# Second heads scale their keys before the second half-scan, squares go ahead of weight splits, the second token pair is loaded in halves, and the first value weights are loaded from ScalarE's queue

## The chip, the cores and the metric

The kernel runs on all 8 cores of one Trainium2 chip. Each core computes 128 of the 1,024 rows of the output and exchanges nothing with the others. The metric is the device time in microseconds of the slowest core. All times are in microseconds (us) unless marked ns.

## The reference

One layer of a hybrid encoder. With DEPTH = 1 the token mixer is stick-breaking attention, and a dense SwiGLU block follows; both sit between RMSNorms.

```python
x: (1, 1024, 1024) float32
hn    = rmsnorm(x, ln_mix_pre)
mixed = stick_breaking_mixer(hn, w_qkv, w_o)      # 16 heads of 64, strictly causal
x     = x + rmsnorm(mixed, ln_mix_post)
hn    = rmsnorm(x, ln_ffn_pre)
x     = x + rmsnorm(swiglu_ffn(hn, w_gu, w_down), ln_ffn_post)   # D_FF = 2816
# the mixer, for each head and each query t, over keys s < t:
z     = q @ k.T / 8
A[t,s] = sigmoid(z[t,s]) * prod_{s<j<t} (1 - sigmoid(z[t,j]))
out   = A @ v
```

## The kernel before

**Data.** Each core takes the tokens up to and including its own 128 rows, reversed and padded with zeros, so that the running product over later keys becomes a product scan from the left. To keep float32 precision every operand of a matmul is split into a rounded part and a remainder, `hi` by ScalarE (an ACTIVATE Copy that writes fp32r) and `lo` by VectorE (input minus `hi`); a product then is three matmuls, hi·hi, hi·lo and lo·hi. Weights come in 512 KB units of 128 x 1,024 (`UNITS`); `split_hi(n)` and `split_lo(n)` split one unit. SyncE's queue (SP) loads the units in the order in which they are used, and waits where a buffer (`raw_of`) is not free yet.

**No scheduler.** Each engine's program is written out by hand; the engines meet at semaphores only. An engine works strictly in its own written order, so a wait of one instruction holds up everything behind it on that engine.

**Stage 1, values and queries.** The tokens come as four pairs of 128-row slices of x transposed (`load_x(i, ...)`, 1 MB a pair; pair 0 in two halves of 512 KB, each half being 512 tokens of both slices of the pair). `tokens_high(i)` on ScalarE multiplies a piece by the norm's gain and rounds it; `tokens_low(i)` on VectorE makes the remainder. `values_high(j)`, `values_low(j)` split halves of the two value units, `square(kt)` on ScalarE squares slice kt and `add_square(kt)` on VectorE adds it to a running sum that later gives the norm. TensorE runs `first_values(kt)` (24 matmuls of 256 columns: 8 token tiles by three) and `q_unit(kt)` (6 matmuls of 512 columns). `x_steps(kt, t)` says how many pieces must be split before tile t of slice kt may start. The query units go through few slots (`Q_SLOTS = [2, 3, 0, 2, 3, 2, 0, 1]`): `split_hi` of unit q5 may write slot 2 only when TensorE has used q3. After the eighth slice TensorE sums the squares over the partitions (L971), VectorE adds the epsilon (L709), GpSimd takes the inverse root (L619), and the rest of the queries and the first keys follow.

**Stage 2, attention.** Sixteen heads `e`, two to a pair `p` (h = 0 is the first, h = 1 the second head of the pair), four to a quarter. During head e TensorE computes half h of the keys of the *next* pair (`k_tiles(p + 1, h, ...)`), the scores of head e (`scores`, L1002 and L1003), transposes the weights of head e - 1 (`weights_transpose`, L1016) and multiplies them by the values (`weigh_values`, L1028). VectorE runs the two half-scans (`scan(e, 0)`, `scan(e, 1)`, L750), scales the next keys (`k_scale`, L679), multiplies the scan into the sigmoids (`weigh`, L755), makes the remainders of the keys (`k_low`, L734) and of the transposed weights (`weights_low`, L741), and adds up the heads (`head_sum`, L763 to L768). ScalarE takes the sigmoids and the `hi` parts (`k_high`, L503, between `k_scale` and `k_low`). At the end of a quarter TensorE computes the next quarter's values (`v_tile`), whose banks are those that `k_scale` reads. `scores(e)` of the next pair waits for `k_low`; `weights_transpose(e)` waits for `weigh(e)` (`a_done`); `v_tile(q, 1)` waits for the `k_scale` of the quarter's last head; `out_project(0)` after head 13 waits for the last one.

**Stage 3, feed-forward.** After the mixer's norm (x2), the tokens are transposed and split (`hT2_hi`, `hT2_lo`), and `first_gate_up` runs while ScalarE squares x2 (`junk2`, L567), VectorE adds the halves (`mean_of_halves`, L640) and GpSimd takes the inverse root (L612). Then eleven chunks `f` of 256 hidden columns: `gate_up(f)` of four units, sigmoid on ScalarE (`sg`), `gated` and `hid` on VectorE, `hidden_transpose(f)`, `down(f)` of two units. ScalarE and VectorE split six units a chunk around these operations, three right after `sg` or `hid`, three after `hidT_hi` or `hidT_lo`.

## Time and profile before

| what | us |
|---|---|
| median of 3 runs | 380.13 (380.0 to 382.03) |
| the profiled execution's own time | 380.14 |
| its span, slowest core (core 5) | 378.3 |
| spans of the 8 cores | 377.4 to 378.3 |
| TensorE busy | 360.2 (95% of the span) |
| VectorE busy | 292.6 (77%) |
| ScalarE busy | 207.5 (55%) |
| GpSimd busy | 11.7 (3%) |

The profiled execution is one execution, recorded on every core; the page shows the slowest. Its time is 1.84 us more than that core's span, which lies around the span. An engine that is busy 77% of the time can still be the one that others wait for: the waits, by stage, tell it.

### The profile page before, as it was taken

To read this page: it belongs to the slowest core of one execution; us is meant where nothing else is said; L and a number is where in the kernel's file an instruction comes from. 1 tells how busy PE (TensorE), PEld (TensorE's weight loads), DVE (VectorE), ACT (ScalarE), POOL (GpSimd) and SP (SyncE) were. 2 spreads that over 40 slices of the span, in tenths; PEclk is the share of its full clock that TensorE was granted. 3 is DMA by queue.
4 is the path that set the end of the run, shared out by engine and by line. 5 is a ranking of instruction groups with operands and counts; after the bars stand their busy time and mean duration, and the time that the engine had idled before them with its cause. 6 is when DMAs were issued, how large, how long until landed. Compare 5 with 4: busy or idle time off the path is not lost.

```text
span 378.3 us, 5352 instructions; the slowest of 8 cores (377.4 to 378.3 us)
## 1 busy us (share of the span) xinstructions
PE 360.2 (95%) x2055; PEld 304.9 (81%) x2055; DVE 292.6 (77%) x430; ACT 207.5 (55%) x316; POOL 11.7 (3%) x20
## 2 busy tenths in 40 slices
PE   7799999989999999999999999999989899999993
PEld 3788988878999878999878999866668688888882
DVE  1789477799961799861798851789879999999973
ACT  3877374855241665241665231554579666777751
POOL 4000202000000000000000000000010000000000
PEclk9999999999999999999999999999999999999999
DMA  6994551112021011021011010789999999999901
GB/s 193 311 299 165 181 133 57 44 28 96 0 61 52 29 45 41 0 67 47 30 39 45 0 57 0 232 268 317 288 336 352 339 327 311 343 345 348 301 10 55
DMA packets 19609, 58.54 MB, mean 155 GB/s; under 512 B 1920, under 2 KB 6272, under 8 KB 19584
## 3 DMA queue, kind: packets, MB, share of 16 engines
q1 hardware_dynamic: 19296, 57.68, 47.0%
q10 hardware_dynamic: 288, 0.53, 0.5%
q8 instruction: 16, 0.26, 0.3%
q14 instruction: 9, 0.07, 0.1%
HBM read 57.68 MB, written 0.52 MB: 154 GB/s over the span
## 4 chain that ended last, share of the span: by engine, by line
PE 50%; issue 25%; DVE 13%; DMA 4%; ACT 4%; SPq 3%; POOL 1%; POOLq 0%; DVEq 0%; ACTq 0%
PE bank L885 13%; PE bank L887 13%; PE bank L886 13%; DMA raw<-in_units 4%; DVE stay L750 4%; PE bank L1016 3%; DVE AT L741 2%; PE bank L1028 2%; DVE kk L734 2%; PE bank L1002 2%; SPq L377 2%; PE bank L1003 1%; ACT kk L503 1%; ACT w_hi L417 1%; ACT AT L518 1%
## 5 line engine op out<-in xcount | busy, mean ns | idle before, releaser
L885 PE MATMUL bank<-w_hi,hnT_hi 128*128 128x256 f32 (+1 forms) x208 | 61.2, 294 | 1.9 <-DVE w_lo L634 1.4
L886 PE MATMUL bank<-w_lo,hnT_hi 128*128 128x256 f32 (+1 forms) x208 | 60.6, 291 | 0.0
L887 PE MATMUL bank<-w_hi,hnT_lo 128*128 128x256 f32 (+1 forms) x208 | 60.6, 291 | 0.0
L885 PE MATMUL bank<-hnT_hi,w_hi 128*128 128x512 f32 x128 | 51.0, 398 | 0.0
L634 DVE TENSOR_TENSOR w_lo_f<-raw_f,w_hi 128x1024 fp32r<-128x1024 f32 x42 | 49.1, 1219 | 1.6 <-ACT w_hi L417 1.6
L750 DVE TENSOR_TENSOR_SCAN stay<-stay,diag_one 128x512 f32<-128x512 f32 x32 | 40.0, 1251 | 13.0 <-ACT A L511 11.8
L887 PE MATMUL bank<-hnT_hi,w_lo 128*128 128x512 f32 x128 | 50.1, 391 | 0.0
L886 PE MATMUL bank<-hnT_lo,w_hi 128*128 128x512 f32 x128 | 49.9, 390 | 0.0
L503 ACT ACTIVATE kk<-k_tmp 64x512 fp32r<-64x512 f32 x32 | 20.2, 632 | 41.5 <-DVE k_tmp L679 41.2
L417 ACT ACTIVATE w_hi<-raw_f 128x1024 fp32r<-128x1024 f32 x42 | 41.7, 1054 | 1.0 <-PE bank L887 0.9
L885 PEld LDWEIGHTS bank<-w_hi,hnT_hi 128*128 128x128 f32 x208 | 39.8, 191 | 3.1 <-DVE w_lo L634 1.8
L417 ACT ACTIVATE w_hi<-raw 128x1024 fp32r<-128x1024 f32 x34 | 35.2, 1058 | 10.9 <-PE bank L887 7.3
L887 PEld LDWEIGHTS bank<-w_hi,hnT_lo 128*128 128x128 f32 x208 | 39.8, 191 | 0.7
L886 PEld LDWEIGHTS bank<-w_lo,hnT_hi 128*128 128x128 f32 x208 | 39.8, 191 | 0.6
L671 DVE SCALAR_TENSOR_TENSOR V<-bank,rstd,V 128x128 fp32r<-128x128 f32 x64 | 18.4, 345 | 24.7 <-ACT V L445 24.6
L445 ACT ACTIVATE V<-bank,rstd 128x256 fp32r<-128x256 f32 x32 | 14.2, 477 | 38.5 <-PE bank L887 28.9
L1133 PE MATMUL bank<-w_hi,hT_hi 128*128 128x512 f32 x80 | 32.3, 404 | 0.9 <-DVE w_lo_f L634 0.9
L634 DVE TENSOR_TENSOR w_lo<-raw,w_hi 128x1024 fp32r<-128x1024 f32 x22 | 26.8, 1220 | 5.3 <-ACT w_hi L417 5.2
L509 ACT ACTIVATE stay<-bank 128x512 f32<-128x512 f32 x32 | 19.4, 606 | 16.1 <-PE bank L1003 15.9
L887 PEld LDWEIGHTS bank<-hnT_hi,w_lo 128*128 128x128 f32 x128 | 24.0, 188 | 5.2
L885 PEld LDWEIGHTS bank<-hnT_hi,w_hi 128*128 128x128 f32 x128 | 24.1, 188 | 4.5 <-DVE w_lo L634 0.2
L886 PEld LDWEIGHTS bank<-hnT_lo,w_hi 128*128 128x128 f32 x128 | 24.1, 188 | 4.3
(123 smaller groups left out, 712.8 us busy)
## 6 DMA issues: line engine op xcount, KB each, us to landing
raw_f<-in_units SPq DMA_DIRECT2D x42, 512.0 KB, 13.4
raw<-in_units SPq DMA_DIRECT2D x39, 512.0 KB, 5.3
raw_e<-in_units SPq DMA_DIRECT2D x14, 512.0 KB, 14.9
x_in<-in_xT SPq DMA_DIRECT2D x3, 1024.0 KB, 14.5
x_in<-in_xT SPq DMA_DIRECT2D x2, 512.0 KB, 6.2
raw_h<-in_units SPq DMA_DIRECT2D x2, 512.0 KB, 6.9
raw<-in_units SPq DMA_DIRECT2D x2, 256.0 KB, 6.3
g_post<-in_mix_post SPq DMA_DIRECT2D x1, 512.0 KB, 4.4
```

The source lines that it names most:

```text
L417: nc.scalar.activation(w_hi(n), raw_at(n), ACT.Copy).then_inc(w_hi_ready, 1)
L445: nc.scalar.activation(v_parts(t)[0], v_bank(q, t), ACT.Copy, scale=rstd[:, t:t + 1]).then_inc(v_hi, 1)
L503: copy = nc.scalar.activation(kk[OWN[h], p % 2, h, cols(c)], k_tmp[OWN[h], c, :], ACT.Copy)
L509: nc.scalar.activation(stay[:, e % 2, 1 + c * HALF:1 + (c + 1) * HALF], ZB[c][:, :], ACT.Sigmoid, scale=-Z_SCALE)
L634: nc.vector.tensor_tensor(w_lo(n), raw_at(n), w_hi(n).bitcast(F32), ALU.subtract).then_inc(w_lo_ready, 1)
L671: low = nc.vector.scalar_tensor_tensor(out=lo[:, r], in0=v_bank(q, t)[:, r], scalar=rstd[:, t:t + 1], in1=hi[:, r].bitcast(F32), op0=ALU.m ...
L750: nc.vector.tensor_tensor_scan(run, run, diag_one[:, cols(c)], so_far, ALU.mult, ALU.add).then_inc(scan_done, 1)
L885: nc.tensor.matmul(dst, a_hi_, b_hi, start=start, stop=False)
L886: nc.tensor.matmul(dst, a_hi_, b_lo, start=False, stop=False)
L887: return nc.tensor.matmul(dst, a_lo_, b_hi, start=False, stop=stop)
L1016: mm = nc.tensor.transpose(TB[b][:, i * P:(i + 1) * P], A[:, e % 2, k * P:(k + 1) * P], ident[:, :])
L1133: mm = nc.tensor.matmul(GUB[f % 2][:, :], tok[:, kt, :], w[:, cols(i)], start=first, stop=last)
```

## The change

Five edits in the order of the work.

1. In stage 1 the second token pair is loaded in two halves too, each with a semaphore of its own, and TensorE takes slices 0 to 3 pair by pair and half by half (slice 0 tokens 0 to 511, slice 1 tokens 0 to 511, slice 0 the rest, slice 1 the rest). The pieces are twelve instead of ten.
2. The first half of the first value unit is loaded by ScalarE's queue, behind the gain.
3. Each query unit is used one slice later: q0 after slice 4 instead of slice 3, and q3 after the sum of squares.
4. In attention, VectorE in each second head of a pair scales the next keys before the head's remaining scans, and makes their remainder before the weighing instead of after it.
5. In the feed-forward block the squares of x2 and the mean stand after one unit's split instead of three (ScalarE) or ahead of two splits (VectorE), one unit less is split ahead of chunk 0, and in chunk 0 two units stand before the transposed hidden's parts and four behind it.

```diff
@@ load order, SyncE @@
             load_x(0, slice(0, NT // 2), x_pair[0])
-            sp.dma_start(raw[:, 0, v_cols(0)], units[0, :, v_cols(0)]).then_inc(v_first, 16)
-            load_x(0, slice(NT // 2, NT), x_late)
+            load_x(0, slice(NT // 2, NT), x_late[0])
             sp.dma_start(raw[:, 0, v_cols(1)], units[0, :, v_cols(1)]).then_inc(raw_in[0], 16)
-            load_x(1, every, x_pair[1])
+            load_x(1, slice(0, NT // 2), x_pair[1])
+            load_x(1, slice(NT // 2, NT), x_late[1])
@@ ScalarE @@
             act.dma_start(gain[:, :], g_mix_pre).then_inc(gain_in, 16)
+            act.dma_start(raw[:, 0, v_cols(0)], units[0, :, v_cols(0)]).then_inc(v_first, 16)
...
             square(0)
-            square(1)
             tokens_high(4)
             tokens_high(5)
+            square(1)
+            tokens_high(6)
+            tokens_high(7)
             square(2)
...
-            for n in range(FFN0 + 4, FFN0 + 7):
-                split_hi(n)
+            split_hi(FFN0 + 4)
             for c in range(2):
                 act.wait_ge(x2_done, c + 1)
...
-            split_hi(FFN0 + 7)
-            n = FFN0 + 8
+            for n in range(FFN0 + 5, FFN0 + 7):
+                split_hi(n)
+            n = FFN0 + 7
...
-                for m in range(n, min(n + 3, end)):
+                near, far = (2, 6) if f == 0 else (3, 6)
+                for m in range(n, min(n + near, end)):
                     split_hi(m)
@@ VectorE, attention (h = 1 is the second head of a pair) @@
                 if e % QUARTER:
                     weights_low(e - 1)
+                if h:
+                    k_scale(p + 1, h)
                 if not h or e == 1:
                     scan(e, 0)
                 scan(e, 1)
-                k_scale(p + 1, h)
-                weigh(e)
                 if h:
                     k_low(p + 1, h)
+                else:
+                    k_scale(p + 1, h)
+                weigh(e)
@@ VectorE, feed-forward @@
-            n = FFN0 + 6
+            split_lo(FFN0 + 4)
             mean_of_halves(NORM_X2, 1)
-            split_lo(FFN0 + 4)
             split_lo(FFN0 + 5)
+            split_lo(FFN0 + 6)
+            n = FFN0 + 7
...
-                later = n + (6 if f else 8)
+                n = min(n + far, end)
@@ TensorE @@
-            for kt in range(KT):
+            for pair in range(2):
+                for half in (range(0, 4), range(4, NT)):
+                    for kt in range(2 * pair, 2 * pair + 2):
+                        first_values(kt, half)
+            for kt in range(4, KT):
                 first_values(kt)
-                if 3 <= kt < KT - 1:
-                    q_unit(kt - 3)
+                if kt < KT - 1:
+                    q_unit(kt - 4)
...
-            for kt in range(4, KT):
+            for kt in range(3, KT):
                 q_unit(kt)
```

VectorE's program in head 1, the second head of pair 0, before: the remainders of head 0's weights (AT), two half-scans (stay), the scaling of the next keys (k_tmp), the weighing (A), the keys' remainder (kk), a unit's split (w_lo), the head's sum.

```order
L741 TENSOR_TENSOR AT<-bank,AT 128x4x128 [waits a_hi] x2
L750 SCALAR_TENSOR_TENSOR stay<-stay,diag_one 128x512 [waits sig_done]
L750 SCALAR_TENSOR_TENSOR stay<-stay,diag_one 128x512 [waits scan_done,sig_done]
L679 TENSOR_TENSOR k_tmp<-bank,rstd_b 128x512 [waits k_full]
L755 TENSOR_TENSOR A<-A,stay 128x1024 [waits scan_done]
L734 TENSOR_TENSOR kk<-k_tmp,kk 64x512 [waits k_hi]
L734 TENSOR_TENSOR kk<-k_tmp,kk 64x512
L634 TENSOR_TENSOR w_lo<-raw,w_hi 128x1024 [waits w_hi_ready]
```

The same place of VectorE's program now.

```order
L747 TENSOR_TENSOR AT<-bank,AT 128x4x128 [waits a_hi] x2
L683 TENSOR_TENSOR k_tmp<-bank,rstd_b 128x512 [waits k_full]
L756 SCALAR_TENSOR_TENSOR stay<-stay,diag_one 128x512 [waits sig_done]
L756 SCALAR_TENSOR_TENSOR stay<-stay,diag_one 128x512 [waits scan_done,sig_done]
L740 TENSOR_TENSOR kk<-k_tmp,kk 64x512 [waits k_hi]
L740 TENSOR_TENSOR kk<-k_tmp,kk 64x512
L761 TENSOR_TENSOR A<-A,stay 128x1024 [waits scan_done]
L638 TENSOR_TENSOR w_lo<-raw,w_hi 128x1024 [waits w_hi_ready]
```

The scaling has moved up by two scans in head 1 (by one scan in the later second heads, whose first scan stands ahead of AT), and the weighing has moved down behind the keys' remainder.

VectorE's program at the entry of the feed-forward block, before: splits of units 2 and 3 (w_lo_f), the remainder of the transposed tokens (hT_lo), the mean (ms), the splits of units 4 and 5, then chunk 0.

```order
L634 TENSOR_TENSOR w_lo_f<-raw_f,w_hi 128x1024 [waits w_hi_ready] x2
L839 TENSOR_TENSOR hT_lo<-bank,hT_hi 128x512 [waits m_hi] x2
L640 TENSOR_SCALAR ms<-ss 128x1 [waits sq_done]
L634 TENSOR_TENSOR w_lo_f<-raw_f,w_hi 128x1024 [waits w_hi_ready] x2
L851 SCALAR_TENSOR_TENSOR gated<-bank,rstd,sg 128x256 [waits sg_done,rstd_done]
L856 SCALAR_TENSOR_TENSOR hid<-bank,rstd,gated 128x256 [waits gated_done]
L634 TENSOR_TENSOR w_lo_f<-raw_f,w_hi 128x1024 [waits w_hi_ready] x3
L861 TENSOR_TENSOR hidT_lo<-bank,hidT_hi 128x256 [waits h_hi]
```

The same place of VectorE's program now.

```order
L638 TENSOR_TENSOR w_lo_f<-raw_f,w_hi 128x1024 [waits w_hi_ready] x2
L848 TENSOR_TENSOR hT_lo<-bank,hT_hi 128x512 [waits m_hi] x2
L638 TENSOR_TENSOR w_lo_f<-raw_f,w_hi 128x1024 [waits w_hi_ready]
L644 TENSOR_SCALAR ms<-ss 128x1 [waits sq_done]
L638 TENSOR_TENSOR w_lo_f<-raw_f,w_hi 128x1024 [waits w_hi_ready] x2
L861 SCALAR_TENSOR_TENSOR gated<-bank,rstd,sg 128x256 [waits sg_done,rstd_done]
L866 SCALAR_TENSOR_TENSOR hid<-bank,rstd,gated 128x256 [waits gated_done]
L638 TENSOR_TENSOR w_lo_f<-raw_f,w_hi 128x1024 [waits w_hi_ready] x2
L872 TENSOR_TENSOR hidT_lo<-bank,hidT_hi 128x256 [waits h_hi]
```

Unit 4's split has moved ahead of the mean, unit 6's has come ahead of chunk 0, and two splits instead of three stand ahead of hidT_lo.

## Rows read from the trace of the kernel before

**Rows 1.** TensorE's waits: line, releaser, us in total, times, longest.
```profile
PE bank L922 <- DVE hnT_lo L654: 2.4, 2, 2.1
PE bank L1002 <- DVE kk L734: 2.4, 3, 1.2
PE bank L885 <- DVE w_lo L634: 1.4, 2, 0.9
PE bank L1133 <- DVE w_lo_f L634: 0.9, 1, 0.9
PE bank L1143 <- DVE hid L856: 0.7, 1, 0.7
PE bank L885 <- DVE hidT_lo L861: 0.5, 1, 0.5
```

**Rows 2.** ScalarE's timeline, stage 1: start, us, operation, idle before and releaser.
```profile
14.54 2.19 ACT L429 ACTIVATE hnT_hi<-x_in,gain 128x1024 fp32r<-128x1024 f32 x2 [1.20 <-DMA x_in<-in_xT]
19.83 1.16 ACT L429 ACTIVATE hnT_hi<-x_in,gain 128x1024 fp32r<-128x1024 f32 x1 [0.16 <-DMA x_in<-in_xT]
39.34 2.01 ACT L417 ACTIVATE w_hi<-raw 128x1024 fp32r<-128x1024 f32 x2 [3.81 <-PE bank L887]
```

**Rows 3.** VectorE's timeline, stage 1.
```profile
19.26 1.29 DVE L647 TENSOR_TENSOR w_lo<-raw,w_hi 128x512 fp32r<-128x512 f32 x2
21.59 1.28 DVE L654 SCALAR_TENSOR_TENSOR hnT_lo<-x_in,gain,hnT_hi 128x1024 fp32r<-128x1024 f32 x1
```

**Rows 4.** TensorE's timeline, stage 1.
```profile
24.06 0.50 PE L885 MATMUL bank<-w_hi,hnT_hi 128*128 128x512 f32 x1 [0.92 <-DVE w_lo L634]
29.07 0.50 PE L885 MATMUL bank<-w_hi,hnT_hi 128*128 128x512 f32 x1 [0.48 <-DVE w_lo L634]
41.95 1.84 PE L971 MATMUL bank<-one,sq_sum 128*128 128x1 f32 x16
```

**Rows 5.** Core 7: its span, and the start of its sum of squares on TensorE.
```profile
core 7: 378.0 us, clock 0.997
...
41.18 1.84 PE L971 MATMUL bank<-one,sq_sum 128*128 128x1 f32 x16
```

**Rows 6.** VectorE's timeline, head 1 and the start of head 2.
```profile
76.23 2.60 DVE L750 TENSOR_TENSOR_SCAN stay<-stay,diag_one 128x512 f32<-128x512 f32 x2
78.75 0.67 DVE L679 TENSOR_TENSOR k_tmp<-bank,rstd_b 128x512 f32<-128x512 f32 x1
80.75 1.39 DVE L734 TENSOR_TENSOR kk<-k_tmp,kk 64x512 fp32r<-64x512 f32 x2 [0.21 <-ACT kk L503]
84.79 1.29 DVE L741 TENSOR_TENSOR AT<-bank,AT 128x512 fp32r<-128x512 f32 x2 [0.23 <-ACT AT L518]
```

**Rows 7.** TensorE's timeline, end of the first quarter.
```profile
98.44 0.38 PE L885 MATMUL bank<-w_hi,hnT_hi 128*128 128x256 f32 x1 [0.48 <-DVE k_tmp L679]
101.41 1.04 PE L1016 MATMUL bank<-ident,A 128*128 128x128 f32 x8
```

**Rows 8.** TensorE and VectorE, heads 13 and 14.
```profile
251.12 1.09 PE L1016 MATMUL bank<-ident,A 128*128 128x128 f32 x8
...
251.27 1.39 DVE L734 TENSOR_TENSOR kk<-k_tmp,kk 64x512 fp32r<-64x512 f32 x2 [0.20 <-ACT kk L503]
```

**Rows 9.** ScalarE, VectorE, TensorE at the feed-forward block's entry; VectorE in a later chunk.
```profile
277.14 2.94 ACT L417 ACTIVATE w_hi<-raw_f 128x1024 fp32r<-128x1024 f32 x3
...
281.55 0.21 DVE L640 TENSOR_SCALAR ms<-ss 128x1 f32<-128x1 f32 x1 [2.18 <-ACT junk L567]
...
282.95 0.50 PE L1133 MATMUL bank<-w_hi,hT_hi 128*128 128x512 f32 x1 [0.86 <-DVE w_lo_f L634]
...
331.71 3.50 DVE L634 TENSOR_TENSOR w_lo_f<-raw_f,w_hi 128x1024 fp32r<-128x1024 f32 x3 [0.28 <-ACT w_hi L417]
```

**Rows 10.** Core 2, windows: busy us (instructions) by engine, granted clock, DMA.
```profile
7.50:9.30 1.80, 0.01 (x1) 0.00 (x0) 1.09 (x2) 0.63 (x1) 0.00 (x0) 1.00 0.77 224
10.50:12.00 1.50, 1.50 (x9) 1.50 (x9) 1.50 (x3) 1.50 (x4) 0.00 (x0) 0.50 1.01 344
```

More of the change, by code:

```diff
@@ L202, in encoder_rows @@
         x_pair = [sem(f"x_pair{i}") for i in range(KT // 2)]
-        x_late = sem("x_late")
+        x_late = [sem(f"x_late{i}") for i in range(2)]
         table_ready = sem("table_ready")
@@ L320, in x_piece @@
         def x_piece(i):
-            kt, toks = (i // 2, slice(i % 2 * HALF, (i % 2 + 1) * HALF)) if i < 4 else (i - 2, slice(0, SEQ))
+            pair, j = divmod(i, 4)
+            kt, toks = (2 * pair + j % 2, cols(j // 2)) if i < 8 else (i - 4, slice(0, SEQ))
             tiles = slice(toks.start // P, toks.stop // P)
@@ L326, in x_arrived @@
         def x_arrived(i):
-            kt = x_piece(i)[0]
-            return (x_late if i < 4 and i % 2 else x_pair[kt // 2]), 16
+            pair = x_piece(i)[0] // 2
+            return (x_late[pair] if i < 8 and i % 4 >= 2 else x_pair[pair]), 16
         def x_steps(kt, t):
-            return 2 * kt + t // 4 + 1 if kt < 2 else kt + 3
+            return 4 * (kt // 2) + t // 4 * 2 + kt % 2 + 1 if kt < 4 else kt + 5
         def v_cols(j):
@@ L586, in _ @@
                 nc.scalar.activation(hidT_hi[:, f % 2, :, :], four(TB[f % 2][:, 0:CHUNK]), ACT.Copy).then_inc(h_hi, 1)
-                for m in range(min(n + 3, end), min(n + 6, end)):
+                for m in range(min(n + near, end), min(n + far, end)):
                     split_hi(m)
-                n = min(n + 6, end)
+                n = min(n + far, end)
             for c in range(2):
@@ L686, in _ @@
             values_low(1)
-            add_square(1)
             tokens_low(4)
             tokens_low(5)
+            add_square(1)
+            tokens_low(6)
+            tokens_low(7)
             add_square(2)
@@ L857, in _ @@
                                                in1=gated[:, f % 2, :], op0=ALU.mult, op1=ALU.mult).then_inc(hid_done, 1)
-                for m in range(n, min(n + 3, end)):
+                near, far = (2, 6) if f == 0 else (3, 6)
+                for m in range(n, min(n + near, end)):
                     split_lo(m)
@@ L862, in _ @@
                                         hidT_hi[:, f % 2, :, :].bitcast(F32), ALU.subtract).then_inc(h_lo, 1)
-                later = n + (6 if f else 8)
-                for m in range(min(n + 3, end), min(later, end)):
+                for m in range(min(n + near, end), min(n + far, end)):
                     split_lo(m)
-                n = min(later, end)
+                n = min(n + far, end)
             dve.wait_ge(gain_out_in, 16)
@@ L909, in v_tile, with first_values @@
                 mm.then_inc(v_full, 1)
-            def first_values(kt):
+            def first_values(kt, tiles=range(NT)):
                 u, i = divmod(kt, VKT)
@@ L917, in first_values @@
                 w = slice(i * VW, (i + 1) * VW)
-                for t in range(NT):
+                for t in tiles:
                     if t % 4 == 0:
```

22 lines of the change are left out of this document (11 added, 11 removed).

## The prediction

> **What bounds the kernel now.** The profiled execution took 380.14 us (span 378.3, so 1.84 lies around it), the median of the runs is 380.13; the sum below is made against 380.14 and holds for the median as well. First I read the busy shares: TensorE is busy for 360.2 of 378.3 us, so its work, which the change leaves as it is, is the floor, and only the 18.1 us in which it stands idle can be won. Some of them lie ahead of its first and behind its last instruction, and no edit touches these. Then the waits of TensorE [rows 1]: what is left is a dozen short stalls, and the releaser is VectorE each time. They lie in three places. In stage 1 TensorE waits for the tokens' remainders (2.4) and for query units' remainders (1.4, [rows 1, 4]). In attention it waits three times for the keys' remainders (2.4, longest 1.2) and once, 0.48, for a bank that the key scaling empties [rows 1, 7]. At the entry of the feed-forward block it waits 0.9 + 0.7 + 0.5 [rows 1]. The windows show no other resource at its limit there: ScalarE never waits for a weight transfer after stage 1. Between stalls TensorE sets the pace, so a stall that goes is worth its full length, unless what was queued behind the moved work is late next. I go through the stages in that way.
>
> **Stage 1: halves, the value weights' queue, later queries. 0.8 us.** TensorE's pace: from 29.07 to 41.95 it did three slices and three query units, 4.29 a pair [rows 4]; with 24 matmuls of 256 columns against 6 of 512 I take 2.9 for a slice and 1.4 for a query unit. Slices 0 to 3 start near 8.4 and need 11.5, so they can end near 20 if tokens are there. The second pair lands whole at 14.54 [rows 2]; its first half then lands near 12.5 (half of 1 MB at the rate of that stretch is 2.1 us), so slices 2 and 3 no longer start at 17.15 but follow slices 0 and 1 almost at once: the 2.1 stall goes. What is late next is slice 4: the third pair lands at 19.83, ScalarE rounds for 1.16 [rows 2], VectorE's remainder takes 1.28 [rows 3] and by then has its adds behind it (it ends them near 20.7), so slice 4 starts at 22.4. The stall has moved there, up to 2.4 us long, and with it all of what lies ahead is hidden, the moved 256 KB load too.
> Before, five slices and q0 were done when q1 began at 29.07. Now they are done at 22.4 + 2.9 + 1.4 = 26.7, and q1 is needed only after slice 5, so its 0.48 wait goes too: 2.3 us ahead on this core. Then one part is given back. Unit q5 is split only when TensorE has used q3; ScalarE waited for exactly that at 39.34 [rows 2]. With q3 behind the sum of squares, only q4 (1.4) covers the rounding (about 1.06), the remainder (1.2) and two hand-offs (0.2) of q5: a new stall of 1.05. Net 1.25 on core 5. It was late, though: on core 7 (span 378.0) the sum of squares began at 41.18 instead of 41.95 [rows 5], so it had q1 at 28.3 where the new order gives 26.7; it wins 1.6 - 1.05 = 0.5. The slowest core after is max(378.3 - 1.25, 378.0 - 0.5) = 377.5, so this stage gives 0.8. Bounds: 1.6 if the third pair lands as much earlier as one 256 KB piece is long (0.8) because that piece went through the other queue; -0.3 if slice 4's tokens come 1.1 later, since two token queues interleave and VectorE's adds come later.
> The two queues: no row shows two large loads on both queues at once, and the total up to slice 4 is the same, so I take no gain and no loss.
>
> **Attention: scaling first, weighing last, in second heads. 1.65 us.** In head 1 VectorE ran two scans (2.6), then scaled (0.6), weighed (1.2) and made the keys' remainder, which began at 80.75 and released the scores at 82.20 [rows 6]. Now the scaling starts at 76.3, ScalarE's rounding (1.27) is hidden behind the scans, and the remainder runs from 79.4 to 80.8: scores start without the 1.2 stall. What is late next is VectorE itself: its work in this stretch is the same, its only idle pieces are 0.21 and 0.23 [rows 6], so the weights' remainders of head 1 come at 84.4 instead of 84.79 and TensorE gets back 0.6 of the 1.2, standing about 0.6 at the weighing of the values. In head 3 the scaling before the scan takes away the 0.48 at 98.44 [rows 7]. But the weighing comes 1.4 later (the remainder of the keys), near 100.65, and the transposes, which were reached at 101.41 [rows 7] and would now be reached near 100.2, wait 0.45 for it. Quarter one: 101.41 - 100.65 = 0.76.
> Heads 5 and 9 are alike: the two other stalls of the 2.4 [rows 1], 0.59 and 0.56, go whole; the weighing ends some 1.4 later but the transposes are reached 1.7 after that. In heads 7 and 11 the transposes had 2.1 us of room, and 0.6 is left.
> Head 13 loses. Its transposes start at 251.12 when the weighing has just been done [rows 8]; now the remainder of the keys, 1.39, stands ahead of the weighing, which ends at 252.5. The transposes and scores of head 14 come 1 us later, but VectorE still has the head's sum (1.25) to do, so head 14's scan starts only 0.25 later. -0.25. In sum 0.76 + 0.59 + 0.56 - 0.25 = 1.66. Bounds: 2.9, all the stalls of this stage; 0, if the late weighing takes back in the first quarter and head 13 what the others give.
>
> **Feed-forward. 2.2 us.** Before, ScalarE split three units (2.94) ahead of the squares, VectorE stood 2.18 for them before the mean, and unit 4's remainder came behind the mean: TensorE waited 0.86 at 282.95 [rows 9]. Now unit 4's rounding ends at 278.1, its remainder runs 279.3 to 280.5 in VectorE's former idle time, and is there when TensorE asks at 282.1. The squares end at 279.65, the mean at 280.7, the inverse root well before the first sigmoid, which waits for TensorE in any case. Then hid of chunk 0 is ready near 284.0 (needed at 285.0), units 6 and 7 at 283.0 and 285.1 (needed 285.1 and 286.5), hid of chunk 1 at 292.2 (needed 293.7) since four splits instead of five stand ahead of it: the 0.7 goes; hidT_lo of chunk 1 at 296.0 (needed 296.8): the 0.5 goes. 0.86 + 0.74 + 0.54 = 2.1, and adding up the new times gives 2.3 at the start of down(1); I take 2.2. Later chunks: VectorE's slack is 0.28 a chunk [rows 9], small but never negative, and transfers have not been waited for. Bounds: 2.3 and 0.9, the latter if only the first stall goes.
>
> **The sum.** 0.8 + 1.65 + 2.2 = 4.65; 380.14 - 4.65 = 375.5.
>
> **Rivals.**
> A. TensorE's clock falls in the new, longer stall ahead of slice 4. Core 2 stood idle for 1.8 us behind its warm-up and was then granted 0.50, the 1.2 GHz level, through the whole window to 12.0 [rows 10]; core 5 idled 2.1 us at slice 2 [rows 1] and kept full clock. Against it: the stall is 2.4 us at most, after a long busy stretch. Price: some 3.2 us at half speed (an estimate, twice the length of the window shown), 1.6 lost, on the path since TensorE sets the pace behind it: 377.1. One such core is enough.
> The Trainium skill (TensorE: Matmul & The Clock Gate, HAM oscillation) says that a gap in the matmuls can put the array back to half clock until it has been busy again; by it the sum would be 377.1 on a core whose gap is long enough, and without it 375.5. Core 2's rows agree with that rule, core 5's 2.1 us without a fall show that such a gap need not do it.
> B. Attention gives nothing: VectorE is saturated in the first quarter, and the late weighings cost at heads 1, 3, 11 and 13 what heads 5 and 9 give. For it: 0.44 us of idle time only [rows 6]; against it: the room counted at heads 5, 7, 9. 375.5 + 1.65 = 377.15.
> C. In the feed-forward block the stalls move instead of going: chunk 0's four far splits come late for chunk 2's units. 375.5 + 1.3 = 376.8. Two or three of A, B, C together end at 378.4 to 380.
> D. Slower than before, by one mechanism: the weighing of each of the seven second heads, 1.39 later plus a wait for ScalarE's rounding in front of the keys' remainder (0.21 before, [rows 6]), holds up the transposes each time. If none had room, 7 x 1.6 = 11.2 would be added and the 2.9 of stalls won: 380.14 - 0.8 - 2.2 - 2.9 + 11.2 = 385.4. It decides from 0.85 us a head on; I count 0.45 at head 3, 1.4 at head 13 with most of it hidden, and none at the others.
>
> **How the numbers follow.** Chances: forecast 0.52, A 0.14, B 0.12, C 0.08, combinations 0.08, D 0.06. The forecast's own range is 374.5 to 376.5. The range that holds 8 in 10 must take in A, B and C whole (376.8 to 377.15) and, on the low side, the upper bounds of stages 1 and 2 in part (0.8 + 1.25 less): 373.8 to 377.9. About 0.5%, 1.9 us, is what a measurement of this kernel can tell from no change, so faster is below 378.2: forecast, A, B, C, 0.86; same, the combinations, 0.08; slower 0.06.
>
> **What would show it.** Right: TensorE's waits list a single stall of 1 to 2.9 us at slice 4 (hnT_lo) and one near 1 us at q5 (w_lo); none at 82 and none at the later scores (kk); small new ones released by A (the weighing) at the transposes of heads 3 and 13; no wait between 282 and 372 in the feed-forward block. The granted clock stays 1.00 in the windows from 20 to 30 us on all cores. Wrong: a granted clock of 0.5 behind the stall (A), waits for A at most second heads (B, D), w_lo_f or hidT_lo in the waits past 285 (C), or slices 2 and 3 still waiting for tokens.

## The result, and the profile after

The changed kernel takes 378.74 us (median of 14 runs, 376.38 to 393.16), the kernel before 380.1 (14 runs, same chip). The ratio is 0.9955, 95% interval 0.9937 to 0.9974: faster by 0.45%, 1.7 us, where 4.65 were forecast. The time lies 0.8 us above the forecast's range.

In some executions of any of these kernels pairs of cores are granted 0.81 of full clock over a hundred microseconds and more; such executions, where they stand out from a kernel's others, are left out of its ratio, and where they were nearly all of them, no ratio is given and only cores whose mean granted clock is above 0.98 are read.

Spans of the profiled execution (379.34 us), core by core:

```profile
core 0: 374.8 us, clock 0.994
core 1: 372.8 us, clock 0.997
core 2: 373.7 us, clock 0.992
core 3: 374.0 us, clock 0.993
core 4: 377.5 us, clock 0.989
core 5: 373.1 us, clock 0.997
core 6: 374.4 us, clock 0.994
core 7: 376.5 us, clock 0.988
```

Before, the eight lay between 377.4 and 378.3. Now they lie between 372.8 and 377.5, and span and clock go together: the cores at 0.997 are 5 us below before, as the sum of the prediction has it (378.3 - 4.65 = 373.65), the cores at 0.988 and 0.989 are at 376.5 and 377.5. The time is that of the slowest of eight. That holds beyond this one execution: in 12 of the 13 executions that the ratio rests on, the slowest core has a mean clock of 0.983 to 0.989, and in the one where it has 0.993 the kernel took 376.38 us. So two questions stand: are the terms of the sum right, and what holds up single cores?

TensorE's waits on the slowest core (line, releaser, us in total, times, longest), to be held against [rows 1]:

```profile
PE bank L1030 <- DVE A L761: 2.5, 2, 2.1
PE bank L932 <- DVE w_lo L651: 2.1, 1, 2.1
PE bank L932 <- DVE hnT_lo L658: 1.9, 1, 1.9
PE bank L895 <- DVE w_lo L638: 1.1, 1, 1.1
PE bank L1042 <- DVE AT L747: 0.6, 2, 0.4
PE bank L1107 <- DVE x2g L843: 0.5, 2, 0.3
```

The waits for kk, w_lo_f, hid and hidT_lo are gone on all eight cores. New and long are three: 2.1 at the transposes of head 13 (L1030, A), 2.1 ahead of the first real matmul (L932, w_lo; 0 to 1.9 before), 1.1 at q5 (L895). The 1.9 at hnT_lo is the stall ahead of slice 4. The first two and this one show in TensorE's timeline with what lies ahead of them; first ScalarE's first rounding on cores 4 and 7, then TensorE on core 4:

```profile
8.70 0.63 ACT L424 ACTIVATE w_hi<-raw 128x512 fp32r<-128x512 f32 x1 [3.30 <-DMA raw<-in_units]
...
10.09 0.63 ACT L424 ACTIVATE w_hi<-raw 128x512 fp32r<-128x512 f32 x1 [4.72 <-DMA raw<-in_units]
...
10.11 0.39 PE L932 MATMUL bank<-w_hi,hnT_hi 128*128 128x256 f32 x1 [2.14 <-DVE w_lo L651]
25.43 0.36 PE L932 MATMUL bank<-w_hi,hnT_hi 128*128 128x256 f32 x1 [1.86 <-DVE hnT_lo L658]
...
252.35 1.31 PE L1030 MATMUL bank<-ident,A 128*128 128x128 f32 x8 [2.12 <-DVE A L761]
```

The value weights on ScalarE's queue let ScalarE begin at 7.64 to 10.09; before it was 6.75 to 7.96. And the clock: the windows (busy us of TensorE, weight loads, VectorE, ScalarE, GpSimd, then TensorE's granted clock, DMA share, GB/s) of core 4 and then of core 1:

```profile
12.00:15.00 3.00, 3.00 (x17) 2.87 (x17) 1.20 (x2) 1.95 (x4) 0.00 (x0) 0.64 1.04 363
254.00:256.00 2.00, 2.00 (x5) 1.22 (x4) 1.35 (x3) 1.74 (x4) 0.00 (x0) 0.50 0.98 307
...
12.00:15.00 3.00, 3.00 (x27) 3.00 (x26) 2.22 (x4) 3.00 (x5) 0.00 (x0) 1.00 1.01 356
...
252.00:254.00 2.00, 2.00 (x12) 1.47 (x11) 1.72 (x2) 1.12 (x3) 0.00 (x0) 1.00 0.94 328
```

Both cores stood idle in both places (core 4 for 2.14 and 2.12 us, core 1 for 1.78 and 2.12). Core 4 was then granted half clock, 1.2 GHz, each time, and core 1 kept 2.4 GHz. Behind head 13 cores 0, 3, 4, 6 and 7 fell, behind the warm-up cores 2, 4 and 7.

**Three stretches.** Two instructions that stand once in the program cut each core's span: the sum of squares on TensorE, and the first transposes of the feed-forward input x2g. Core 0 of before, then cores 1 and 4 of the changed kernel:

```profile
41.33 1.84 PE L971 MATMUL bank<-one,sq_sum 128*128 128x1 f32 x16
...
273.84 0.66 PE L1093 MATMUL bank<-ident,x2g 128*128 128x128 f32 x4 [0.23 <-DVE x2g L834]
```

```profile
38.11 1.84 PE L985 MATMUL bank<-one,sq_sum 128*128 128x1 f32 x16
...
272.19 0.66 PE L1107 MATMUL bank<-ident,x2g 128*128 128x128 f32 x4 [0.23 <-DVE x2g L843]
...
41.16 1.84 PE L985 MATMUL bank<-one,sq_sum 128*128 128x1 f32 x16
...
276.83 0.66 PE L1107 MATMUL bank<-ident,x2g 128*128 128x128 f32 x4 [0.23 <-DVE x2g L843]
```

| | start to sum of squares | to x2g | to the end |
|---|---|---|---|
| before, 8 cores | 40.65 to 41.95 | 232.50 to 232.62 | 103.73 to 104.23 |
| changed, clock kept | 37.52 to 38.37 (5 cores) | 234.06 to 234.12 (3 cores) | 100.61 to 101.05 (8 cores) |
| changed, clock fell | 38.59, 40.26, 41.16 | 235.60 to 235.71 (5 cores) | none ahead of the last matmuls |

The middle stretch is the same on every core to 0.1 us, so a single trace measures an edit there. A fall at head 13 is worth 235.7 - 234.1 = 1.6 us. The middle stretch of the changed kernel holds q3 and the wait at q5, which before lay ahead of it; experiment 2 gives their size.

In the first stretch a fall does not always lie on the path, and it doesn't on the slowest core. The second half of core 4's first token pair reached ScalarE only at 13.05, and slice 4's rounding began 2.8 us later than on core 5. ScalarE on core 4, then on core 5:

```profile
13.05 1.34 ACT L430 ACTIVATE hnT_hi<-x_in,gain 128x512 fp32r<-128x512 f32 x2 [3.10 <-DMA x_in<-in_xT]
22.36 1.14 ACT L430 ACTIVATE hnT_hi<-x_in,gain 128x1024 fp32r<-128x1024 f32 x1
...
19.57 1.13 ACT L430 ACTIVATE hnT_hi<-x_in,gain 128x1024 fp32r<-128x1024 f32 x1
```

TensorE on core 4, half clock behind the warm-up and all, still stood idle for 1.86 us ahead of slice 4. So what core 4 loses in this stretch comes from its late tokens, whose cause no run shows. On cores 2 and 7, which fell too, no stall is left ahead of slice 4: there the fall is on the path.

### The profile page after: what moved, and what is told of

It reads as the page before. It is cut to its first block, busy times and chain, and to the rows that moved or that the text cites. A ratio compares the mean times of both kernels' runs of the same rounds, so it can differ in the third digit from the quotient of the medians.

```text
span 377.5 us, 5359 instructions; the slowest of 8 cores (372.8 to 377.5 us)
## 1 busy us (share of the span) xinstructions
PE 360.2 (95%) x2055; PEld 307.5 (81%) x2055; DVE 293.4 (78%) x432; ACT 207.4 (55%) x318; POOL 11.8 (3%) x20
## 4 chain that ended last, share of the span: by engine, by line
PE 55%; issue 25%; DVE 13%; DMA 3%; ACT 2%; POOL 1%; POOLq 0%; DVEq 0%; SPq 0%; ACTq 0%
PE bank L895 13%; PE bank L897 13%; PE bank L896 13%; PE bank L1030 3%; DMA x_in<-in_xT 3%; PE bank L1042 3%; PE bank L1054 2%; PE bank L1016 2%; PE bank L1017 2%; DVE stay L756 2%; DVE AT L747 1%; DVE kk L740 1%; DVE w_lo_f L638 1%; DVE A L761 1%; PE bank L932 1%
## 5 line engine op out<-in xcount | busy, mean ns | idle before, releaser
L895 PE MATMUL bank<-w_hi,hnT_hi 128*128 128x256 f32 (+1 forms) x208 | 61.0, 293 | 1.1 <-DVE w_lo L638 1.1
L895 PE MATMUL bank<-hnT_hi,w_hi 128*128 128x512 f32 x128 | 50.9, 398 | 0.0
L895 PEld LDWEIGHTS bank<-w_hi,hnT_hi 128*128 128x128 f32 x208 | 39.8, 191 | 2.1 <-DVE w_lo L638 1.5
L522 ACT ACTIVATE AT<-bank 128x512 fp32r<-128x512 f32 x32 | 17.7, 607 | 21.6 <-PE bank L1030 21.6
L895 PEld LDWEIGHTS bank<-hnT_hi,w_hi 128*128 128x128 f32 x128 | 24.1, 188 | 4.5 <-DVE w_lo L638 0.2
```

The lines of the kernel that those rows point to most:

```text
L522: nc.scalar.activation(AT[:, 4 * b:4 * b + 4, 0, :], four(TB[b][:, :]), ACT.Copy).then_inc(a_hi, 1)
L895: nc.tensor.matmul(dst, a_hi_, b_hi, start=start, stop=False)
```

## The experiments

They ran in five groups on four chips (experiments 1 to 4; 5; 6 and 7; 8; 9); within a group all kernels share one chip and its runs of the kernel before. On the chips of the first two groups every kernel, the one before too (388.84 and 386.9 us), shows a lower mean clock, and the traces there 0.81 over much of the feed-forward block, so the last stretch is compared only on the other chips.

**1. Edit 4 alone (attention).** The kernel before, with the attention part of the change:

```diff
+                if h:
+                    k_scale(p + 1, h)
                 if not h or e == 1:
                     scan(e, 0)
                 scan(e, 1)
-                k_scale(p + 1, h)
-                weigh(e)
                 if h:
                     k_low(p + 1, h)
+                else:
+                    k_scale(p + 1, h)
+                weigh(e)
```

> The kernel before with edit 4 alone (attention). Clock theory: TensorE's waits at the keys' remainders (1.23, 0.59, 0.56) go, a wait of about 2.1 us appears at the transposes of head 13, and behind it the granted clock falls to 0.5 on some cores; a core without a fall has a span near 376.0 (1.65 below 377.6), a core with one near 377.7, and the slowest of eight usually has one: time 379.3 to 380.3, no gain against 380.1. Rival, the forecast's own reading (the wait at head 13 costs only what VectorE's chain does not hide, no clock in it): all cores near 376.0, time 378.5.

Measured: 388.5 us, ratio 0.9987 (0.9971 to 1.0003). The middle stretch is 231.23 to 231.31 on the three cores that kept their clock and 232.84 to 232.95 on the five that fell at head 13 (before 232.55). The edit gives 1.28 us, not 1.65, and a core that falls has lost 0.3 by it. The stall of 2.1 is there with the attention part alone.

**2. Edits 1 to 3 alone (stage 1).** The changed kernel with attention and feed-forward block of before.

> The kernel before with edits 1 to 3 alone (halves, value weights on ScalarE's queue, later queries). Clock theory: the value weights come later, TensorE idles 1.3 to 4 us behind its warm-up, the clock falls to 0.5 on some cores behind that gap; undisturbed cores 376.5 to 377.1, cores with a fall 378 to 380, time 379.5 to 381. Rival, the forecast's reading: all cores 376.8 to 377.5, time 379.3.

Measured: 390.7 us, ratio 1.0042 (1.0024 to 1.006): slower, but on cores 6 and 7 alone. Their median spans are 388.6 and 388.9, those of the kernel before 386.6 and 386.7; on the other six cores the medians differ by 0.6 at most. The trace shows core 6 at 0.81 from 18 to 38 us (third number from the end):

```profile
18.00:38.00 20.00, 20.00 (x136) 19.29 (x135) 18.16 (x17) 14.25 (x15) 0.00 (x0) 0.81 0.78 228
```

So the slower time isn't shown to come from the new waits; on six cores this part gives nothing. TensorE is idle for 0.8 to 3.15 us behind its warm-up, and cores 1, 3, 4 and 6 fell to half clock behind it. On the six cores at full clock the middle stretch is 235.29 to 235.35, 2.77 more than before: q3 (1.4) and the wait at q5 (1.11), and 0.26 that neither row lists. The sum is consistent: 232.55 - 1.28 + 2.77 = 234.04, and the changed kernel has 234.1.

**3. Edit 5 alone (feed-forward).** The kernel before with the new splits and their order.

> The kernel before with edit 5 alone (feed-forward). Both theories: the waits of 0.86, 0.74 and 0.54 go, nothing takes their place, no clock fall: all cores 2.1 to 2.2 below 377.6 to 378.3, time 377.9.

Measured: 388.04 us, ratio 0.9967 (0.9954 to 0.9981). The three waits are gone on every core. Its size can't be read on this chip; experiment 8 gives it.

**4. Value weights back on SyncE's queue,** the rest as changed:

```diff
-            act.dma_start(raw[:, 0, v_cols(0)], units[0, :, v_cols(0)]).then_inc(v_first, 16)
...
             load_x(0, slice(0, NT // 2), x_pair[0])
+            sp.dma_start(raw[:, 0, v_cols(0)], units[0, :, v_cols(0)]).then_inc(v_first, 16)
```

> The changed kernel, but the first half of the first value unit is again loaded on SyncE's queue, behind the first token half. Clock theory: the first slice starts at 8.2 to 9.4 instead of 9.1 to 11.5, falls of the clock ahead of 15 us become rare, those at head 13 stay; cores with no fall 372.5, with one 374.3, time 376.3 to 377. Rival (the queue does not matter, the cores that are late are late because their transfers are slow at that time): spans spread as in the changed kernel, 372 to 377.5, time 378.2 to 379.

Measured: 388.4 us, ratio 0.9982 (0.9967 to 0.9998), beside 0.9987 and 1.0042 above. In its trace no core fell behind the warm-up, one (core 5) fell behind the stall ahead of slice 4, one (core 7) near 42 us, and seven of eight fell at head 13. The first real matmul comes at 7.25 to 9.23 instead of 9.05 to 11.49, but the time won is then idle ahead of slice 4, as core 4's waits show:

```profile
PE bank L932 <- DVE hnT_lo L658: 2.5, 2, 1.9
PE bank L932 <- DVE w_lo L651: 1.6, 1, 1.6
```

**5. Which of the two places, and clock or wait?** Side by side: the changed kernel itself; head 13 weighing first; that with the weights back; and the changed kernel with all its waits, but TensorE busy in two of them.

> The changed kernel itself, once more, beside the three below on one chip and against the kernel before. Both theories: the ratio seen first, 0.9955, give or take 0.002 (378.4 us if the kernel before takes 380.1 here); stall of 2.1 us ahead of head 13's transposes, TensorE idle for 1.3 to 4.4 us behind the warm-up, and on a chance subset of the cores a granted clock of 0.50 for some 3 us behind one or the other.

Measured: 386.62 us, 0.9995 (0.998 to 1.001). Five of eight cores fell at head 13 again (middle stretch 235.65 to 235.71 against 234.08 to 234.11). The change's ratio is 0.9955 there and 0.9995 here, and their intervals do not meet: what it gives hangs on the chip.

```diff
                 scan(e, 1)
+                if e == HEADS - 3:
+                    weigh(e)
                 if h:
                     k_low(p + 1, h)
...
-                weigh(e)
+                if e != HEADS - 3:
+                    weigh(e)
```

> The changed kernel, but head 13 weighs its values before the keys' remainder as the kernel before did (the key scaling stays ahead of the scan). Clock theory (a core that stands idle near 2.1 us ahead of head 13's transposes may be granted half clock for some 3 us, and one of eight nearly always is): the idle time of 2.1 goes down to under 0.3, in exchange for a later remainder of the keys (up to 1.4 us later at head 13's scores, where before there was no wait), no core shows 0.50 between 250 and 256 us, and the slowest core gains 1.0 to 1.9 us on the changed kernel. Rival (the clock does not matter, VectorE's work sets the pace there): the stall only moves to the scores of the next heads and the time stays within 0.5 us of the changed kernel.

Measured: 385.53 us, 0.9966 (0.9947 to 0.9984), 1.1 us less than the changed kernel. The wait at head 13 is 0.59, no wait appears at its scores, no core fell there, and the middle stretch is 232.93 to 233.06 on all eight: 1.1 less than the changed kernel's cores that kept their clock, 2.7 less than those that fell.

> Head 13 as in the run before this one, and the first value weights back on SyncE's queue between the two halves of the first token pair. Clock theory: both places where the clock fell are gone (idle behind the warm-up under 1 us, none above 1.2 us at head 13), so the slowest core gains 1.5 to 3 us on the changed kernel: ratio to the kernel before 0.988 to 0.991 (375.6 to 376.7 us against 380.1). Rival: whatever stands ahead of slice 4 is hidden behind that slice's tokens, so this is the same as the run with head 13 alone.

Measured: 384.28 us, 0.9927 (0.9909 to 0.9945; 6 executions). The median is another 1.25 us down, less than forecast. Its profiled execution doesn't say where: sums of squares at 37.53 to 40.74, against 36.81 to 40.24 with head 13 alone. No core fell behind the warm-up in it (cores 0, 4 and 6 did with head 13 alone), but cores 1, 4 and 6 fell behind stalls of 2.23, 1.86 and 1.69 ahead of slice 4.

The fourth kernel tells clock from wait:

```diff
-WARM = 13
+WARM = 26
...
             out_project(0)
+            pe.wait_ge(sig_done, 2 * HEADS - 4)
+            for _ in range(16):
+                nc.tensor.transpose(ZB[1][:, 0:P], ident[:, :], ident[:, :])
             weights_transpose(HEADS - 3)
```

> The changed kernel with all its waits left where they are, but TensorE kept at work in two of them: 26 instead of 13 warm-up matmuls, and 16 transposes of the identity into a bank that is overwritten (unused work) ahead of head 13's transposes. Clock theory: the real work starts no earlier than in the changed kernel (first real matmul 9 to 11.5 us, head 13's transposes at the same distance from the scan), but no core is granted less than 0.95 behind either place, and the slowest core gains 1 to 2.5 us on the changed kernel. Rival (the waits themselves cost the time): the same time as the changed kernel within 0.5 us, or slower by the work that was added, up to 1 us.

Measured: 385.47 us, 0.9965 (0.9948 to 0.9983), 1.15 us less than the changed kernel beside it. TensorE on core 2 at head 13, and the window behind it:

```profile
249.64 1.91 PE L1086 MATMUL bank<-ident 128*128 128x128 f32 x16
251.91 1.09 PE L1030 MATMUL bank<-ident,A 128*128 128x128 f32 x8 [0.36 <-DVE A L761]
...
252.00:254.00 2.00, 2.00 (x13) 1.79 (x14) 1.62 (x6) 1.33 (x3) 0.00 (x0) 1.00 0.79 219
```

The transposes start no earlier, since the middle stretch is 234.01 to 234.14, the changed kernel's to 0.05 us, but now on all eight cores. No real work starts earlier, the first real matmul came at 9.72 to 11.94 (9.52 to 11.06 beside it), and the kernel is faster. The one fall to half clock ahead of the last matmuls is on core 2, where the longer warm-up still left a wait of 1.94. So it is the clock: the rival of the waits themselves can't give this difference. The wait at head 13 has a price of its own beside it: shortened from 2.12 to 0.59 it gave 1.1 on cores that never fell.

**6. The moved load alone.** The kernel before with v_first on ScalarE's queue:

```diff
-            sp.dma_start(raw[:, 0, v_cols(0)], units[0, :, v_cols(0)]).then_inc(v_first, 16)
...
             act.dma_start(gain[:, :], g_mix_pre).then_inc(gain_in, 16)
+            act.dma_start(raw[:, 0, v_cols(0)], units[0, :, v_cols(0)]).then_inc(v_first, 16)
```

> The kernel before with one line moved: the first 256 KB of value weights go through ScalarE's queue instead of SyncE's. Theory of a shared load (two queues divide the DMA engines between them, so weights that stood second in one queue now land beside the token loads instead of ahead of them): the weights land 1 to 3 us later (ScalarE's first rounding of them ends near 8.7 to 10.1 us instead of 6.8 to 8.0), TensorE stands idle 1.3 to 4.4 us behind its warm-up on most cores, some cores are granted half clock behind that, and the slowest core loses 0 to 2 us: ratio 1.000 to 1.005. Rival (the load was hidden behind the tokens of later slices, as the prediction had it): first matmul and time as the kernel before within 0.5 us.

Measured: 380.59 us, ratio 0.9999 (0.9986 to 1.0011). Here the rival is right as to the time and the first theory as to the landing. On core 7:

```profile
9.38 0.63 ACT L422 ACTIVATE w_hi<-raw 128x512 fp32r<-128x512 f32 x1 [0.58 <-DMA raw<-in_units]
...
10.79 0.58 PE L922 MATMUL bank<-w_hi,hnT_hi 128*128 128x256 f32 x1 [2.78 <-DVE w_lo L647]
```

The weights land up to 1.8 us later on a core, two cores fall behind the warm-up and one behind slice 2, but in the kernel before the wait for the second token pair at slice 2 [rows 1] takes nearly all of it up: the sums of squares come at 40.44 to 42.34, against 40.65 to 41.95.

**7. Three versions further.** Four more warm-up matmuls on the version of both repairs; q3 ahead of the sum of squares on the same version; both:

```diff
-                if kt < KT - 1:
-                    q_unit(kt - 4)
+                q_unit(kt - 4)
...
-            for kt in range(3, KT):
+            for kt in range(4, KT):
                 q_unit(kt)
```

> The version with the weights back on SyncE's queue and head 13's weighing first (0.9927 of the kernel before), and 17 instead of 13 warm-up matmuls, which end some 0.9 us later. Clock theory: that version already shows full clock on all cores from 6 to 20 us, so four more warm-up matmuls find nothing to prevent: same ratio, 0.991 to 0.994. Rival (late waits on some cores still cost clock in some executions): 0.3 to 0.8 us less. Loss, if the warm-up now ends after the first weights are ready on the slowest core: up to 0.9 us more.

> The same version with query unit q3 ahead of the sum of squares again, as in the kernel before. The 1.1 us wait of TensorE at q5 came from q3's place behind the sum; it goes on every core. Theory of the prediction (TensorE sets the pace, so a wait that goes is worth its length, less what comes late because the sum of squares is 1.4 us later): 0 to 1.1 us less, ratio 0.990 to 0.9927. Rival (VectorE sets the pace of what follows and the sum of squares is what it waits for): 0 to 1.4 us more, ratio up to 0.9963, with a new wait of TensorE at the first head.

> Both of the last two together. If both theories hold, as the run with q3 ahead: 0.990 to 0.9927; the four warm-up matmuls alone neither gain nor lose over 0.3 us beside it.

Measured on cores at full clock (none has a ratio): medians 372.05, 370.6 and 370.9 us, against 377.9 for the kernel before beside them; the longest of the four cores of an undisturbed die, in the median, 374.0, 372.1 and 371.8, against 378.35. With q3 back the middle stretch is 230.16 to 230.27 on all eight cores of the last version, 2.77 less than with the repairs alone (232.97), and the sum of squares comes about 1.4 later, so the wait at q5 was worth 1.3 to 1.5 us, its length and a little more. The four warm-up matmuls show no effect.

**8. The chip with full clock once more.** The changed kernel, both repairs, both repairs with the feed-forward block of before, and the filled waits:

> The changed kernel once more, as the neighbour that the next three are compared with on one chip. Both theories: 0.9955 to 0.9995 of the kernel before, the two ratios seen so far; cores that are granted full clock throughout have spans some 5 us below those of the kernel before, and each fall, behind the warm-up or at head 13, adds 1.2 to 1.9 us to the core that has it.

Measured: six comparable executions at 378.32 to 379.37 us (median 378.6), ratio 0.9918 (0.9884 to 0.9951; only three of the kernel before could be compared, 380.79, 381.72 and 383.0, so the better ratio is that of a slower neighbour). Two cores fell at head 13, five behind the warm-up.

> Weights back on SyncE's queue and head 13's weighing first, once more, beside the changed kernel. Clock theory: 1.5 to 3 us less than the changed kernel on the slowest core, spans of the eight cores within 2 us of each other, no 0.50 behind the warm-up or at 250 to 256 us. On a chip that holds full clock late in the program 0.986 to 0.990 of the kernel before. Rival (another limit, granted clock 0.81 from the feed-forward block on, comes in more often when the earlier stalls are gone, and takes the gain back): die medians 10 us above the others in most executions, and no undisturbed execution of all eight cores.

Measured: one comparable execution, 376.34 us; median of the full-clock cores 373.5, against 374.8 for the changed kernel and 378.7 for before. The spans are 371.4 to 374.5. No core fell at head 13, one fell behind the warm-up, and two fell at a third place, behind the stall ahead of slice 4. On core 5 (start, and the windows of that core):

```profile
22.66 0.36 PE L935 MATMUL bank<-w_hi,hnT_hi 128*128 128x256 f32 x1 [1.86 <-DVE hnT_lo L658]
...
24.00:28.00 4.00, 4.00 (x20) 3.85 (x20) 2.11 (x3) 1.22 (x2) 0.00 (x0) 0.61 0.96 289
```

So the weights' queue doesn't mend the loss in stage 1: the stall goes from the one place to the other and may cost the clock at either.

> The same as the run before this one, but with the feed-forward block of the kernel before. Theory that its stalls (0.86, 0.74 and 0.54 us) are worth their length: 2.1 us more than the run before this one. Rival (the block without stalls is what brings on the clock of 0.81 late in the program): fewer cores at 0.81 from 283 us on than in the run before this one, and so the same time or less.

Measured: no ratio. Full-clock cores 376.2 in the median against 373.5, so the new feed-forward block is worth 2.7; the last stretch is 104.15 to 104.57 against 100.62 to 102.71. Six of the eight cores of the faster block took more than 101, and there ScalarE waits for weight transfers, which it does nowhere in this stretch on core 1 of the kernel before. All its waits behind x2g that a transfer ended, core 1:

```profile
ACT w_hi L419 <- DMA raw_f<-in_units: 3.2, 6, 1.0
...
ACT w_hi L419 <- DMA raw_e<-in_units: 1.4, 3, 0.9
ACT w_hi L419 <- DMA raw<-in_units: 1.2, 2, 0.6
```

The expectation's rival, that the block without stalls brings on the clock of 0.81, found nothing for it: with the old block that clock was met in eight of eight executions.

> The changed kernel with dummy work in two of its waits, once more. Clock theory: 1 to 2.5 us less than the changed kernel beside it although no wait is shorter, no core granted half clock at head 13. Rival: as the changed kernel within 0.5 us.

Measured: one comparable execution, 376.11 us, 2.5 below the changed kernel's median beside it. Its eight spans are 372.1 to 374.3, the middle stretch 234.00 to 234.12 on all eight, and no core is granted less than 1.00 in any window up to 340 us. With single executions this is weaker than experiment 5, but here the size can be read at full clock: all waits kept, no fall, and the kernel takes 376.1 where 375.5 was forecast.

**9. The tightest version once more,** both repairs and q3, with 17 and with 13 warm-up matmuls.

> Weights back on SyncE's queue, head 13's weighing first, q3 ahead of the sum of squares, 17 warm-up matmuls. On cores at full clock throughout it had spans near 371, 7 us below the kernel before. Clock theory: on a chip where all eight cores keep full clock late in the program the slowest core falls to 0.981 to 0.986 of the kernel before; on one where every kernel runs at 0.81 to 0.87 there, 0.985 to 0.991. Rival (one of the eight still falls, and the slowest core gives most of it back): 0.990 or more.

> The same with 13 warm-up matmuls. As the run before this one within 0.3 us if the waits behind the warm-up are short enough without the four more; 0.3 to 1 us more if single cores are granted half clock there.

Measured: neither has a ratio, and the question stayed open. The raw medians are 401.82 and 402.46 us over eight executions each, beside 380.21 for the kernel before. Of the 32 executions of the versions with q3 ahead, in two groups, none had all eight cores at full clock; of the 28 of the kernel before beside them 27 had. Why was not found. So a span of 370.6 us on an undisturbed core is measured, and a faster kernel isn't.

## Why the prediction was wrong

**The terms.** On cores that keep their clock the sum comes out: 372.8 and 373.1 us against 373.65. That is in part luck, since its parts had other sizes, and their errors offset each other.

- Feed-forward: 2.2 forecast. The last stretch went from 103.7 to 104.2 down to 100.6 to 101.05, about 3.2. The mechanism was right and the term too small, because a stall was priced at its listed length. The first stall and the transposes of hid, chunks 0 to 2, on core 0 of before:

```profile
282.22 0.50 PE L1133 MATMUL bank<-w_hi,hT_hi 128*128 128x512 f32 x1 [0.85 <-DVE w_lo_f L634]
...
285.12 0.38 PE L1143 MATMUL bank<-ident,hid 128*128 128x128 f32 x2
294.60 0.44 PE L1143 MATMUL bank<-ident,hid 128*128 128x128 f32 x2 [0.73 <-DVE hid L856]
303.95 0.38 PE L1143 MATMUL bank<-ident,hid 128*128 128x128 f32 x2
```

and on core 1 of the changed kernel:

```profile
282.28 0.38 PE L1157 MATMUL bank<-ident,hid 128*128 128x128 f32 x2
290.71 0.38 PE L1157 MATMUL bank<-ident,hid 128*128 128x128 f32 x2
299.14 0.38 PE L1157 MATMUL bank<-ident,hid 128*128 128x128 f32 x2
```

Counted from x2g they come at 11.28, 20.76, 30.11 before and 10.09, 18.52, 26.95 after: 1.19, 2.24 and 3.16 us won, where 0.85, 1.58 and 2.13 were listed. Each stall costs 0.34 more than its row says. Part of that shows in the timeline: back to back these matmuls start 0.23 apart while each is listed with 0.39, and a stall breaks that overlap.

- Attention: 1.65 forecast, 1.28 measured. The places were right: no wait for kk any more, 0.41 at the weighing of the values in head 1 (0.6 forecast) and 0.44 at the transposes of head 3 (0.45). The step that failed is head 13, "1.4 ... with most of it hidden", net 0.25. The wait is 2.12, and shortening it to 0.59 gave 1.1. Without it the part would have given some 2.4 (1.28 + 1.1), where 1.91 were forecast for the rest. The prediction delayed the weighing by 1.4 against transposes that had been reached just in time, and left out how much earlier TensorE now reaches them. Core 5 of the changed kernel:

```profile
249.63 1.09 PE L1030 MATMUL bank<-ident,A 128*128 128x128 f32 x8 [2.12 <-DVE A L761]
```

Counted from its sum of squares (38.37) and less the 2.77 of q3 and its wait, these transposes start at 208.5, before at 209.2 [rows 8]: the weighing that releases them is 0.7 earlier in spite of its new place, but TensorE is 2.8 earlier, and stands idle for the difference.

- Stage 1: 0.8 forecast. With q3 and its wait added (2.77), the five cores that kept their clock are at 40.3 to 41.1, before 40.65 to 41.95: about 0.3 to 0.8. The wait at q5 is 1.11 (1.05 forecast), q1 doesn't wait, slices 2 and 3 follow at once. The stall ahead of slice 4 is 0.33 to 1.09 on these five cores, none on cores 2 and 7, and 1.86 on core 4; it is not near 2.4, since what lies ahead of it became late.

**The steps that made it wrong.** First, "with it all of what lies ahead is hidden, the moved 256 KB load too". TensorE stood idle for 1.3 to 4.4 us behind the warm-up, and the first slice started at 9.05 to 11.49, not near 8.4. On the five cores that kept their clock there, this was hidden as forecast, with a stall still left at slice 4. What was not hidden is the clock: on cores 2 and 7 half clock behind waits of 2.65 and 4.37 used up that slack and more (sums of squares at 38.59 and 40.26, against 38.06 in the mean of the five). Second, rival A named the right mechanism, took 1.6 us for it (measured 1.6 at head 13; in part luck, as the window shown is 1.5 long and twice that is 3.0, not 3.2) and gave it a chance of 0.14, because it looked for it at slice 4 alone. The new stalls behind the warm-up and at head 13 were not weighed for it, though the row of core 2 [rows 10] showed a fall behind a wait of 1.8 at just the first of them. On the slowest core of the profiled execution 377.5 = 372.95 (mean of cores 1 and 5) + 1.6 for the fall at head 13 + 2.9 in stage 1 (41.16 against 38.24, the mean of these two), and the 2.9 is the late token load shown above, not the clock; the next, core 7 at 376.5, has a fall on its path in both places. Third, the slowest of eight was taken from two cores' walks through stage 1. If a fall comes on every second core and nothing forecasts which, one of eight nearly always has it: the chance belonged in the forecast, and not beside it.

Over the traces with a stall of 2.1 at head 13 (experiments 1 and 4, and three of the changed kernel) 24 of 40 cores fell, from two to seven of the eight in a trace; with 0.59 there (both repairs twice, and head 13 alone) none of 24; with the stall filled none of 16. Filling the stalls gave 1.15 us on one chip and 2.5 on another, the second from a single execution. The Trainium skill (TensorE: Matmul & The Clock Gate, HAM oscillation) says that gaps can set the array back to half clock; the traces agree that they can, and show beside it that the same gap leaves the next core at full clock.

Rivals B and D are out: the attention part gives 1.28, and the late weighings hold the transposes for 0.44 at head 3 and 2.12 at head 13 and nowhere else. C is out: no wait of TensorE in the feed-forward block behind x2g on any core.

Open: what made core 4's tokens late, why one core falls behind a stall and the next doesn't, why 6 executions of both repairs were 1.25 us below head 13 alone on one chip, and why the tightest version is granted 0.81 late in nearly every execution.

## What to carry to other kernels

A stall can have three prices: its row, about a third of a microsecond more (three stalls in the feed-forward block here), and the chance of a slower clock behind it. Behind the stall of 2.1 us here 24 of 40 cores fell, so with eight cores and the slowest counting nearly every execution pays, unless a later wait takes the fall up. So read the spans and clocks of all cores first, cut the span at instructions that stand once in the program, and compare cores by stretch. Before a load is moved out of one queue into another because a wait covers it, check whether the same change shortens the wait, and whether the idle time that it leaves can cost the clock.

## What the runs showed of the hardware

- The middle stretch of 232 us repeats to 0.1 us over eight cores and over chips: 232.48 to 232.62 in every core at full clock that runs that order. Edits of 0.3 us can be read there from one trace, while the time of the slowest core needs dozens of executions.
- A fall behind head 13 cost 1.6 us on every core that had one, whatever the chip: 232.9 against 231.3, 235.65 against 234.1.
- A load can land later beside another queue's loads: 256 KB on ScalarE's queue beside SyncE's token loads let ScalarE start at 6.91 to 9.38 us with nothing else changed, against 6.75 to 7.96 behind the first token load (traces of two chips). The Trainium skill (DMA: Bandwidth & Descriptors, Queues, rings and completion order) says that each DMA engine takes turns between the queues that have work for it; the later landing agrees, though no row shows the turns.
